# The opening of a hybrid encoder layer: slabs loaded with the tokens, squares ahead of the first sine, tokens turned row by row

### What does this kernel compute?

```python
def rmsnorm(x, g):
    return x * lax.rsqrt(jnp.mean(x * x, axis=-1, keepdims=True) + EPS) * g

def hyena_filters(L, w1, b1, w2, b2, w3, b3, w4, freq, decay):
    # z: 33 position features of 272 positions
    h = jnp.sin(freq * (z @ w1 + b1))
    h = jnp.sin(freq * (h @ w2 + b2))
    h = jnp.sin(freq * (h @ w3 + b3))
    h = (h @ w4).reshape(L, HY_ORDER, 2, C_HY)
    h = h * jnp.exp(-t[:, :, None, None] * jnp.abs(decay))
    k = jnp.concatenate([h[:, :, 0], zeros, h[1:, :, 1][::-1]], axis=0)
    return jnp.fft.rfft(k, axis=0)

def mixer_layer(h, ...):
    z = rmsnorm(h, norm_g) @ w_in                     # (272, 2048) @ (2048, 16384)
    hy_in, hy_gate, fn_in, fn_gate, qkv, na_gate, merge = jnp.split(z, idx, axis=-1)
    y_a = hyena_mixer(*split(short_conv(hy_in)), hyena_filters(...), skip) * silu(hy_gate)
    y_b = fourier_mixer(fn_in) * silu(fn_gate)
    y_c = neighborhood_attention(q, k, v, rpb, meta_bias) * silu(na_gate)
    m = g_a * (y_a @ w_a) + g_b * (y_b @ w_b) + g_c * (y_c @ w_c)
    return h + m @ w_out

# 16 meta tokens + 256 tokens of 2048; one layer, a final rmsnorm, meta tokens dropped
```

### Which lines change?

All 4 first slab loads are issued right behind the tokens' loads, no longer after the second tile has landed. ScalarE loads the table of the square root first and takes all three squares and deviations before the first sine. TensorE turns four rows, then runs the network's second layer, then goes row by row through the first two slabs: six matmuls of row k (three for each of two output tiles), then the turn of row k+4; the network's third layer comes after row 8. VectorE takes the seven reduction steps of layers 2 and 3 one at a time between the rows' low parts. The first filter weights, envelopes, sums and products (`filter_step`, `make_h4`, `filter_xy`, `filter_f`) move by up to a slab in the early part and in the first chunk (`later(c)`).

```diff
--- before.py
+++ after.py
@@ -81,6 +81,11 @@
 def slab_of(c, t):
 
     return EARLY + c * S1 + t
+
+
+def later(c):
+
+    return 1 if c == 0 else 0
 
 
 def bank_of(c, b):
@@ -449,7 +454,6 @@
             sp.dma_start(xin[:, 1, :], x[128:256, :]).then_inc(x_landed[1], 16)
             sp.dma_start(ident[:, :], ident_in).then_inc(ident_landed, 16)
 
-            sp.wait_ge(x_landed[1], 16)
             for w in range(4):
                 sp.dma_start(raw[:, w, :], w_stream[w]).then_inc(w_landed[w], 16)
             for w in range(4, NW):
@@ -662,21 +666,23 @@
                                      half == 1 and k == 7)
                     last.then_inc(half_used, 1)
 
-            def first_slab():
-
-                for nt in range(2):
-                    pe.wait_ge(lo_done, nt + 1)
-                    for k in range(8):
-                        if nt == 0:
-                            pe.wait_ge(xt_lo, k + 1)
-                        elif k == 4:
-                            turn_x(range(12, KT))
-                        cols = slice(128 * k, 128 * k + 128)
-                        last = three(ps[:, nt, 0:L], w_hi[:, 0, nt, cols], w_lo[:, 0, nt, cols], xn_hi[:, k, :], xn_lo[:, k, :],
-                                     k == 0, False)
-                    last.then_inc(half_used, 1)
-                    if nt == 0:
-                        turn_x(range(8, 12))
+            def first_slabs():
+
+                for k in range(KT):
+                    w, kk = k // 8, k % 8
+                    cols = slice(128 * kk, 128 * kk + 128)
+                    pe.wait_ge(xt_lo, k + 1)
+                    for nt in range(2):
+                        if kk == 0:
+                            pe.wait_ge(lo_done, 2 * w + nt + 1)
+                        last = three(ps[:, nt, 0:L], w_hi[:, w, nt, cols], w_lo[:, w, nt, cols], xn_hi[:, k, :], xn_lo[:, k, :],
+                                     k == 0, k == KT - 1)
+                        if kk == 7:
+                            last.then_inc(half_used, 1)
+                    if k + 4 < KT:
+                        turn_x(range(k + 4, k + 5))
+                    if k == 8:
+                        mlp_matmul(2)
 
             def turn(src, bank):
 
@@ -774,29 +780,23 @@
                     last.then_inc(half_used, 1)
 
             mlp_matmul(0)
-            mlp_matmul(1)
             pe.wait_ge(ident_landed, 16)
             pe.wait_ge(meta_scaled, 1)
             pe.wait_ge(x_scaled, 1)
             pe.wait_ge(x1_scaled, 1)
             turn_x(range(4))
-            mlp_matmul(2)
-            turn_x(range(4, 8))
-            first_slab()
-            pe.wait_ge(xt_lo, KT)
+            mlp_matmul(1)
+            first_slabs()
+            proj_slab(2, 2, 0, NM)
             pe.wait_ge(hid_done, 1)
             make_h4(0, 0)
             make_h4(0, 1)
-            proj_slab(1, 0, 1, 0)
+            proj_slab(3, 2, 1, NM)
             make_h4(0, 2)
-            proj_slab(2, 2, 0, NM)
-            proj_slab(3, 2, 1, NM)
             pe.wait_ge(proj_read, 1)
             pe.wait_ge(table_landed["fch"], 32)
             fnet_channels(0, 4)
             fnet_channels(1, 5)
-            pe.wait_ge(table_landed["filt"], 32)
-            filter_xy(0)
             for c in range(CH):
                 for t in range(S1):
                     name, _, n = BLOCKS[t // 2]
@@ -812,19 +812,22 @@
                             pe.wait_ge(zeroed, 5)
                             pe.wait_ge(n1_lo, 1)
                             fnet_channels(2, 4)
+                            pe.wait_ge(table_landed["filt"], 32)
+                            filter_xy(0)
+                    if t == later(c):
                         filter_f(2 * c)
-                    if t == 1:
-                        if c == 0:
-                            pe.wait_ge(table_landed["ftok"], 32)
-                            pe.wait_ge(n1_lo, 3)
-                            fnet_tokens()
+                    if t == 1 and c == 0:
+                        pe.wait_ge(table_landed["ftok"], 32)
+                        pe.wait_ge(n1_lo, 3)
+                        fnet_tokens()
+                    if t == 1 + later(c):
                         make_h4(2 * c + 1, 0)
                         make_h4(2 * c + 1, 1)
-                    if t == 2:
+                    if t == 2 + later(c):
                         make_h4(2 * c + 1, 2)
-                    if t == 4:
+                    if t == 4 + later(c):
                         filter_xy(2 * c + 1)
-                    if t == 5:
+                    if t == 5 + later(c):
                         filter_f(2 * c + 1)
                     if t == 3:
                         pe.wait_ge(fold_done, c * 2 + 1)
@@ -1016,30 +1019,36 @@
 
 
             act.wait_ge(eps_set, 1)
-            A(stat[:, 15:16], stat[:, 11:12], ACT.Sin)
+            A(stat[:, 15:16], stat[:, 11:12], ACT.Sqrt)
             square(2)
-            sine(0)
             deviation(2, 1)
             square(0)
             deviation(0, 2)
             square(1)
             deviation(1, 3)
+            sine(0)
+            act.wait_ge(small_landed, 32)
+            split(0, 0)
+            turned_high(range(1))
+            split(0, 1)
+            turned_high(range(1, 8))
+            split(1, 0)
+            turned_high(range(8, 9))
+            split(1, 1)
+            turned_high(range(9, 10))
             sine(1)
-            act.wait_ge(small_landed, 32)
-            turned_high(range(2))
-            split(0, 0)
-            turned_high(range(2, 5))
-            split(0, 1)
-            turned_high(range(5, 8))
+            turned_high(range(10, KT))
+            sine(2)
+            act.wait_ge(mlp_sin, 3)
+            A(hid_s[0:HID, :], hid[:, :], ACT.Copy).then_inc(hid_hi, 1)
+            act.wait_ge(zeroed, 1)
+
             def weights4(g):
                 act.wait_ge(w4_landed, 32 * g + 32)
                 A(w4_hi[:, :, :], w4s[:, :, :], ACT.Copy).then_inc(w4hi_done, 1)
                 act.wait_ge(dec_landed, 16 * g + 16)
                 A(absd[:, :, :], absd[:, :, :], ACT.Abs).then_inc(dec_abs, 1)
                 act.wait_ge(dec_abs, g + 1)
-
-            weights4(0)
-            sine(2)
 
             def envelope(g, tt):
 
@@ -1073,17 +1082,9 @@
                 A(kspec[0:NM, g % 2, 2, :, :].rearrange("p r n -> p (r n)"), ps[2 * NM:3 * NM, 7, :],
                   ACT.Copy).then_inc(kf_half, 1)
 
-            turned_high(range(8, 12))
-            split(1, 0)
-            act.wait_ge(mlp_sin, 3)
-            A(hid_s[0:HID, :], hid[:, :], ACT.Copy).then_inc(hid_hi, 1)
-            turned_high(range(12, KT))
-            split(1, 1)
-            act.wait_ge(zeroed, 1)
-
             def filter_step(c, t, place_):
 
-                at_ = (t, place_)
+                at_ = (t - later(c), place_)
                 if c >= 0:
                     a = 2 * c + 1
                     if at_ == (0, 0):
@@ -1104,6 +1105,7 @@
                         sd_high(a, 2)
                     if at_ == (4, 2):
                         keep_x(a)
+                at_ = (t, place_)
                 if c + 1 < CH:
                     b = 2 * c + 2
                     if at_ == (15, 1):
@@ -1224,11 +1226,11 @@
                     ins.then_inc(n1_hi, 1)
 
             for p in range(EARLY):
-                filter_step(-1, 16 + p, 0)
+                filter_step(-1, 15 + p, 0)
                 split(p + 2, 0)
-                filter_step(-1, 16 + p, 1)
+                filter_step(-1, 15 + p, 1)
                 split(p + 2, 1)
-                filter_step(-1, 16 + p, 2)
+                filter_step(-1, 15 + p, 2)
                 if p == 1:
                     evac(-1, "fin", 7)
                 if p == 3:
@@ -1347,20 +1349,27 @@
                 ins.then_inc(dve_link, 1)
                 dve.wait_ge(dve_link, turn.n)
 
-            def mlp_layer(layer):
-
-                dve.wait_ge(mlp_mm, layer + 1)
-                link(V.tensor_scalar(red[:, 0, :], ps[0:HID, 3, 0:L], mlpw[:, 3 * HID + layer:3 * HID + layer + 1],
-                                     mlpw[:, 3 * HID + 3:3 * HID + 4], ALU.add, ALU.mult))
-                link(V.tensor_scalar(red[:, 1, :], red[:, 0, :], 1.0 / TWO_PI, MAGIC, ALU.mult, ALU.add))
-                link(V.tensor_scalar(red[:, 2, :], red[:, 1, :], -MAGIC, None, ALU.add))
+            def mlp_step(layer, n):
+
                 c1 = float(np.float32(6.28125))
                 c2 = float(np.float32(TWO_PI - c1))
                 c3 = float(np.float32(TWO_PI - c1 - c2))
-                link(V.scalar_tensor_tensor(red[:, 1, :], red[:, 2, :], -c1, red[:, 0, :], ALU.mult, ALU.add))
-                link(V.scalar_tensor_tensor(red[:, 3, :], red[:, 2, :], -c2, red[:, 1, :], ALU.mult, ALU.add))
-                link(V.scalar_tensor_tensor(red[:, 1, :], red[:, 2, :], -c3, red[:, 3, :], ALU.mult, ALU.add))
```

(37 more changed lines are left out.)

### What did one profiled run look like?

How to read it: one execution, slowest core, us unless ns; L and a number is a source line. 1 busy time by engine, 2 the same in 40 slices (tenths; PEclk the granted TensorE clock), 3 DMA queues, 4 the chain that set the end, 5 groups by cost and what they waited for, 6 DMA issues and landing times.

```text
span 1130.7 us, 17228 instructions
## 1 busy us (share of the span) xinstructions
PE 1105.2 (98%) x7158; PEld 1006.0 (89%) x7158; DVE 771.9 (68%) x1151; ACT 567.6 (50%) x787; POOL 61.8 (5%) x98
## 2 busy tenths in 40 slices
PE   4999999999999999999999999999999999999997
PEld 2999999999999999999999988888888888888885
DVE  6778888778788688786788885555555455455654
ACT  6565555556545456465564554443444444344443
POOL 4030000300001300002000000000000000000000
PEclk9999999999999999999999999999999999999999
DMA  8654443644335534335543475555555555556652
GB/s 317 233 139 168 149 150 122 203 169 150 123 139 187 177 130 150 134 138 187 176 142 131 153 276 186 190 185 199 202 190 186 186 191 188 200 202 246 239 186 111
DMA packets 30493, 201.54 MB, mean 178 GB/s; under 512 B 3872, under 2 KB 4192, under 8 KB 7744
## 3 DMA queue, kind: packets, MB, share of 16 engines
q1 hardware_dynamic: 25024, 180.16, 45.3%
q0 software_dynamic: 5248, 19.77, 5.3%
q10 hardware_dynamic: 144, 0.52, 0.1%
HBM read 195.19 MB, written 5.24 MB: 177 GB/s over the span
## 4 chain that ended last, share of the span: by engine, by line
PE 74%; DVE 15%; ACT 6%; issue 4%; DMA 0%; ACTq 0%; DVEq 0%
PE ps L574 23%; PE ps L575 23%; PE ps L576 23%; DVE w_lo L1328 4%; ACT w_hi L988 2%; DVE prod L1569 1%; DVE prod L1570 1%; PE ps L598 1%; PE ps L579 1%; DVE k_lo L1328 1%; DVE prod L1571 1%; DVE y_lo L1328 1%; DVE prod L1572 1%; ACT y_hi L1189 1%; DVE hm L1415 1%
## 5 line engine op out<-in xcount | busy, mean ns | idle before, releaser
L1328 DVE TENSOR_TENSOR w_lo<-raw,w_hi 128x1024 fp32r<-128x1024 f32 x336 | 409.0, 1230 | 258.4 <-ACT w_hi L988 258.1
L988 ACT ACTIVATE w_hi<-raw 128x1024 fp32r<-128x1024 f32 x336 | 351.2, 1056 | 344.0 <-PE ps L576 342.3
L574 PE MATMUL ps<-xn_hi,w_hi 128*128 128x272 f32 (+2 forms) x1280 | 367.3, 287 | 0.0
L575 PE MATMUL ps<-xn_lo,w_hi 128*128 128x272 f32 (+2 forms) x1280 | 365.4, 285 | 0.0
L576 PE MATMUL ps<-xn_hi,w_lo 128*128 128x272 f32 (+2 forms) x1280 | 365.1, 285 | 0.0
L574 PEld LDWEIGHTS ps<-xn_hi,w_hi 128*128 128x128 f32 x1280 | 242.0, 189 | 2.0
L575 PEld LDWEIGHTS ps<-xn_lo,w_hi 128*128 128x128 f32 x1280 | 241.8, 189 | 0.7
L576 PEld LDWEIGHTS ps<-xn_hi,w_lo 128*128 128x128 f32 x1280 | 242.0, 189 | 0.0
L574 PE MATMUL ps<-w_hi,xg_hi 128*128 128x512 f32 x352 | 137.2, 390 | 0.0
L576 PE MATMUL ps<-w_hi,xg_lo 128*128 128x512 f32 x352 | 137.0, 389 | 0.0
L575 PE MATMUL ps<-w_lo,xg_hi 128*128 128x512 f32 x352 | 136.9, 389 | 0.0
(11 more groups left out here) (265 smaller groups left out, 1394.0 us busy)
## 6 DMA issues: line engine op xcount, KB each, us to landing
raw<-w_stream SPq DMA_DIRECT2D x168, 1024.0 KB, 4.9
branch_y<-ystage POOLq DMA_DIRECT2D x12, 256.0 KB, 3.4
y_raw<-branch_y POOLq DMA_DIRECT2D x3, 1024.0 KB, 6.5
xin<-x SPq DMA_DIRECT2D x2, 1024.0 KB, 6.5
w4s<-w POOLq DMA_DIRECT2D x16, 128.0 KB, 5.9
absd<-decay POOLq DMA_DIRECT2D x8, 256.0 KB, 6.0
h<-x POOLq DMA_DIRECT2D x2, 1024.0 KB, 8.4
rows_t<-rpb POOLq DMA_DIRECT2D x8, 219.0 KB, 6.2
```

The costliest lines, as they stand in the source:

```text
L574: mm(out_ap, a_hi, b_hi, start=first, stop=False)
L575: mm(out_ap, a_hi, b_lo, start=False, stop=False)
L988: A(w_hi[:, w % 2, part, :], raw[:, w % 4, 1024 * part:1024 * part + 1024], ACT.Copy).then_inc(hi_done, 1)
L1328: return V.tensor_tensor(dst, src, hi.bitcast(F32), ALU.subtract)
```

### How fast was the old version?

| | |
|---|---|
| median of 3 runs | 1132.85 us (1132.75 to 1133.38) |
| profiled execution, its own time | 1132.56 us |
| span of its trace | 1130.7 us |
| TensorE (PE) busy | 1105.2 us, 98% |
| VectorE (DVE) busy | 771.9 us, 68% |
| ScalarE (ACT) busy | 567.6 us, 50% |
| share of PE in the chain that ended last | 74% |
| HBM traffic | 200.4 MB, 177 GB/s |

### Faster or slower?

New time over old: 1.0062, so slower.

| | before | changed |
|---|---|---|
| median, same chip | 1132.80 us (1132.66 to 1133.38, 4 runs) | 1139.44 us (1139.18 to 1141.48, 4 runs) |
| ratio | | 1.0062, 95% interval 1.0047 to 1.0077 |
| profiled execution, its own time | 1132.56 us | 1139.62 us |
| span of its trace | 1130.7 us | 1137.8 us |
| TensorE busy | 1105.2 us | 1106.2 us |

A forecast was written before the change was run, and what follows sets the result against it. The prediction took TensorE, waiting for the tokens and then held by a chain of waits through the early slabs, as the limit; -3.6 + 0.5 + 2.0 - 0.3, about -1.4 us, gave 1131.5 us, range 1128.5 to 1140.

The forecast's parts named there:

- The start of the transposes: Opening on TensorE: earlier token squares let the transposes start near 13.3 us instead of 16.94, a term of -3.6 us.
- A wait of 0.5 us for the first slab's splits: Row 0 needs both first-slab halves split behind the sine's table load: +0.5 us beyond four transposes and the network layer.
- The wait ahead of slab 2: Third slab's split, about 4.8 us after the last transpose, against 3.0 us of TensorE matmuls: a wait of +2.0 us.
- The clock staying low through twelve rows: Strongest way to slower: rows mixing six matmuls with a turn take about 2.2 us instead of 1.3; kernel about 1140 us.
- TensorE's own work is the same; moving the filter products by a slab removes a wait of 0.3 at most.: TensorE's work unchanged; the filter products' move by a slab only removes a wait, a term of -0.3 us.

### Why was the prediction wrong?

The prediction was 1131.5 us, no change beyond 0.2%, with a sum of -1.4 us; measured was 1139.44, 6.6 us slower than before (ratio 1.0062, 1.0047 to 1.0077). The forecast range of 1128.5 to 1140 us held the time, but by luck: its upper end had been set by a clock that stays low through the token rows, and that did not happen.

**The main cause.** Between 36 and 66 us two things run nearly level: TensorE's matmuls and a chain of ScalarE and VectorE. In the kernel before TensorE was just the slower one, with a single wait of 0.57 us; in the changed kernel the chain sets the pace: the last token rows, the splits of the next slabs, the exponential's table load and the envelopes, the filter's products and sums and their high and low parts, each waiting for the other engine in turn. The change starts that chain later, while TensorE is asked for less in between. The timelines of the changed kernel, ScalarE, VectorE and TensorE:

```profile
38.97 1.04 ACT L991 ACTIVATE w_hi<-raw 128x1024 fp32r<-128x1024 f32 x1
...
43.11 1.28 ACT L1058 ACT_TABLE_LOAD   x1
...
63.51 1.06 ACT L991 ACTIVATE w_hi<-raw 128x1024 fp32r<-128x1024 f32 x1
64.47 0.43 ACT L1221 ACTIVATE y_hi<-ps 128x129 fp32r<-128x129 f32 x2
```

```profile
51.32 0.69 DVE L1426 TENSOR_TENSOR hm<-ps,envel 128x512 f32<-128x512 f32 x1
...
64.60 1.23 DVE L1330 TENSOR_TENSOR w_lo<-raw,w_hi 128x1024 fp32r<-128x1024 f32 x1 [0.40 <-ACT w_hi L991]
65.74 0.48 DVE L1330 TENSOR_TENSOR y_lo<-ps,y_hi 128x129 fp32r<-128x129 f32 x2
```

```profile
66.17 0.33 PE L578 MATMUL ps<-fch_hi,fi_hi 128*16 128x258 f32 x1 [3.46 <-DVE y_lo L1330]
```

The exponential's table is loaded at 43.11, in the kernel before at 37.73. The first product `hm` is taken at 51.32, before at 42.86: its matmuls now stand behind slab 2 (47.1 us, before 36.8), and it stands behind the fold of the Fourier input. So the Fourier branch's channel products have their low part `y_lo`, which comes after these filter steps on VectorE, only at 65.74, before at 63.33. TensorE may not write its next products before that, since they go into the same PSUM bank. It was there 2.9 us earlier than before (slab 4 ends at 62.75 instead of 65.63), for `filter_xy(0)` now stands behind slab 4. It waited 3.74 us from start to start and then ran to 69.7 us at a granted clock of 0.50. With the channel products moved ahead on the two engines, and nothing else, this wait and the low clock went and the kernel took 1135.85 us: 3.6 us of the loss, shown.

That both engines work strictly through their lists is what makes such a place in the list count. The Trainium skill says of them, in "TensorE: Matmul & The Clock Gate", section "Architectural detail: the array is 16× 32×32, not 1× 128×128", that ScalarE and VectorE are strict first in, first out; the trace agrees: the products lay in PSUM since about 55.7 us, but ScalarE took their high part at 64.47, right behind the split that started at 63.51, and VectorE the low part at 65.74, right behind the split that started at 64.60.

**The sum of the changed kernel**, from its gaps, at the end of slab 13 (7.03 us late, and 7.0 to the end):

| term | us |
|---|---|
| lead of TensorE at the end of slab 3: 1.85, less one pair of filter matmuls (0.47) that only the kernel before had done by then | -1.4 |
| gap ahead of slab 4, 1.05, less a matmul's spacing | +0.9 |
| gap behind slab 4, 3.74, less the same | +3.6 |
| half pace after it, 66.17 to 69.7 | +1.6 |
| the 0.57 us gap of the kernel before, no longer there | -0.4 |
| two gaps behind slabs 11 and 12, 1.50 and 1.47 | +2.7 |
| sum | +7.0 |

**The start of the transposes, 3.6 us earlier.** 3.2 us earlier (13.75 against 16.94): right, a little too large.

**A wait of 0.5 us for the first slab's splits, ahead of the first row of matmuls.** It did not come: row 0 started 0.59 us after the network's last matmul (17.56 to 18.15), just as the next turn did in the kernel before (20.75 to 21.34).

**The wait ahead of slab 2, some 2 us.** 2.01 us, right as a duration. As a term of the sum it had no weight of its own: with the network's third layer early this wait went and the kernel took 1139.20 us, the same. Of the 2 us 1.3 were lost before that place was reached, and the rest in a longer stretch at the low clock behind slab 4.

**The clock staying low through twelve rows, 1140 us.** Did not happen. The clock rose after less than three rows, at 22 us, 6 us earlier than before. That the time came out near 1140 has nothing to do with it; the low clock of this kernel is that behind the 3.74 us wait.

**"TensorE's own work is the same; moving the filter products by a slab removes a wait of 0.3 at most."** This is the step that failed. It took the missing waits of TensorE in the kernel before as proof that the other engines had room. At `y_lo` they had 1.7 us: its first half was done at 63.6 and TensorE went on to the next channel products at 65.4, of which 0.1 is the hand-over. The change moved TensorE's arrival 2.9 us one way and VectorE's delivery 2.4 the other, and 2.9 + 2.4 - 1.7 is the 3.6 us that TensorE waited. With the shift put alone into the kernel before, it took 1136.20 us, 3.4 us more: 1.4 us of waiting behind slab 4, and 3.0 behind slabs 11 and 12, where the second filter's spectrum and the first softmax came late. These last two waits are in all four kernels with the full shift and in neither without it. The one try to remove them in the changed kernel, by moving only the last steps of the second filter back, made it slower (1143.26 us), because TensorE then waited 2.42 and 2.07 us earlier for sums that were as late as before, with the low clock again behind. What would remove them without new waits was not tried, so their share of some 2.7 us is read from the gaps and from the shift alone.

**Was the earlier opening worth anything?** With the row by row opening, the network early and no shift, the kernel took 1135.46 us, 2.6 us more than before, 2.1 in the execution that was traced. The last token row came out of PSUM at 38.9 us instead of 35.8, because each turn now stands behind six matmuls of another row, and everything of the ScalarE and VectorE chain behind it was 2.13 us later, to the same 0.01 us as the end of slab 4. TensorE started 3 us earlier and fed the engines that set the pace 2 to 3 us later. That the turns' new place is the reason is read from the two traces and was not shown by a run of its own. Open is what the earlier loads and squares alone would give; they were not tried alone.

### What carries over to other kernels?

A TensorE without waits is not proof that the others have room: before moving work on TensorE, look up when the operand of each later wait was ready in the old trace and when TensorE asked for it, and subtract what the change does to both sides. Interleaving loads, turns and layers to start TensorE earlier pays only if the engine that feeds the next stage also gets its last input earlier; here it got it later. And a wait taken away ahead of such a point gives only as much as it brings the other engines forward: here 0.8 of 2.0 us, which a longer stretch at the low clock then took.

### What did the runs show of the hardware?

Of TensorE's clock: a wait of 3.74 us (0.33 us of work in 3.70) was followed by 3.2 us at a granted clock of 0.50; after a wait of 3.75 us with all but the same matmuls behind it the stretch was 5.4 us long. Waits of 1.39 and 1.95 us were not followed by any low clock, but two waits of 2.42 and 2.07 us with 0.7 us of matmuls between them were. A wait of 2.0 us ahead of slab 2 stands in four traces with the same matmuls behind it: in three the clock stayed up, in the fourth it fell 1.5 us after the wait had ended and stayed at 0.50 for 3.4 us. So the length of the wait alone does not tell whether the clock falls, or for how long. Raising the clock at the start did not need matmuls in one piece: six matmuls and a turn in alternation brought it up at 22 us, 3.9 us after the first of them, while in the kernel before 7.8 us of turns with a small matmul layer among them (16.94 to 24.7) had not done so. Up to there, 28.4 us in the kernel before and 22 in the changed one, the profile's granted clock reads 1.00 though the spacing of 0.23 us tells the low level, so the spacing of equal matmuls is the safer reading there. Loading a function table took ScalarE 1.28 us each time, with the next activation 0.02 us behind; the Trainium skill, "ScalarE: Activation LUTs", section "What ACT_TABLE_LOAD costs", gives about 1283 ns for the load, and the trace agrees; it adds about 1380 ns of draining at each switch, and there the trace does not agree: the load at 43.11 began when the split before it had just ended, and the next activation started at 44.41.
